# The gate product of the per-layer embedding as three fp32r products of high and low parts

### Which function is being tuned?

```python
    for i in range(DEPTH):                                 # DEPTH = 2, SEQ = 256, D_MODEL = 1024, PLE_DIM = 256
        ...                                                # mixer, then dense FFN (layer 0) or experts (layer 1)
        gate = jax.nn.sigmoid(rms_norm(h, g_ple[i]) @ ple_gate_w[i])      # 256x1024 @ 1024x1024
        h = h + (p[i] @ ple_proj_w[i]) * gate                             # 256x256 @ 256x1024
    return rms_norm(h, g_final)
```

### What does the change do?

The normalized tokens are now kept as a high and a low fp32r part, the gate weights are split slab by slab (high part by ScalarE, low part by VectorE, two slots of each), and every fp32 gate matmul becomes three fp32r matmuls: high x high, high x low, low x high. A slab of the ring is free once it is split, not once it is multiplied. The projection stays in fp32. The fp32 tile `hnT` is no longer allocated in this stage.

```diff
@@ ple_stage
-        norm = NormTurn(K, ctx, vec_at(VEC1, "g_ple", layer), K.cols1, (0, 1, 2, 3, 0, 1, 2, 3))
+        hn = hn_parts(K, ctx)
+        norm = NormTurn(K, ctx, vec_at(VEC1, "g_ple", layer), K.cols1, (0, 1, 2, 3, 0, 1, 2, 3), hn)
+        S = SplitSlabs(K, ctx, name, used=lambda n: pe(("gate", n)))
+        S.count = n_slabs
...
-                W.stream(sp, name, lambda n: pe(("gate", n if n < n_slabs - 1 else count - 1)) if n < n_slabs else pe(("proj", n_slabs - 1)))
+                W.stream(sp, name, lambda n: S.split(n) if n < n_slabs else pe(("proj", n_slabs - 1)))
...
                 def gates(i):
                     n, blocks, bank = parts[i]
-                    t.wait_ge(*W.arrived(first + n))
-                    w = W.slab(first + n, 256)
+                    arrived, w = S.ready(t, n), S.both(n)
+
+                    def ready(kt):
+                        arrived(kt)
+                        norm.ready(t, kt)
+                        if 1 <= kt <= 4:
+                            norm.turn(t, kt + 3)
+
                     for b in blocks:
-                        for kt in range(KT):
-                            if n == 0 and b == 0:
-                                norm.ready(t, kt)
-                            last = nc.tensor.matmul(K.bank[bank][:, rows(b)], K.hnT[:, kt, b * P:(b + 1) * P], w[:, kt, :],
-                                                    start=(kt == 0), stop=(kt == KT - 1))
-                            if n == 0 and b == 0 and kt + 4 < KT:
-                                norm.turn(t, kt + 4)
+                        steps = [([x[:, kt, b * P:(b + 1) * P] for x in hn[0:2]], [part[:, kt, :] for part in w]) for kt in range(KT)]
+                        last = product3(nc, K.bank[bank][:, rows(b)], steps, ready if n == 0 and b == 0 else None)
                     last.then_inc(*pe.mark(("gate", i)))
...
@@ scalar
                 norm.root(a)
+                S.high(a, 0)
                 for kt in range(KT):
-                    norm.whole(a, kt)
+                    norm.high(a, kt)
+                S.high(a, 1)
...
                 for i in every:
                     if i == count - 1:
                         squares(i - 1)
+                    S.high(a, i + 2)
                     sigmoid(i)
...
@@ vector
                 norm.sum(v)
                 norm.scales(v)
+                S.low(v, 0)
+                for kt in range(KT):
+                    norm.low(v, kt)
+                S.low(v, 1)
                 for i, (n, blocks, bank) in enumerate(parts):
+                    S.low(v, i + 2)
                     v.wait_ge(*act(("gate", i)))
```

More of the change, by code:

```diff
@@ L2474, in ple_stage @@
     norm.done()
+    S.done()
     K.h_added.advance(count)
@@ L3155, in block1 @@
                             vec_at(VEC1, "g_ffn", l), K.cols1)
-        with ExitStack() as ctx:
-            K.new_hnT(ctx)
-            if l == 1:
+        if l == 1:
+            with ExitStack() as ctx:
+                K.new_hnT(ctx)
                 moe_stage(K, T, l)
-            ple_stage(K, T, l, f"ple{l}")
+        ple_stage(K, T, l, f"ple{l}")
     row_norm_stage(K, arg["g_final"], True)
```

### What did one profiled run look like?

How to read it: one execution, slowest core, us unless ns; L and a number is a source line. 1 busy time by engine, 2 the same in 40 slices (tenths; PEclk the granted TensorE clock), 3 DMA queues, 4 the chain that set the end, 5 groups by cost and what they waited for, 6 DMA issues and landing times. The chain is left out here.

```text
span 3067.0 us, 46023 instructions
## 1 busy us (share of the span) xinstructions
PE 2870.3 (94%) x17788; PEld 2437.6 (79%) x17788; DVE 2057.7 (67%) x2992; ACT 1527.7 (50%) x2405; POOL 21.0 (1%) x22
## 2 busy tenths in 40 slices
PE   7789999978799999999999899998999999999998
PEld 7566888955677787778777788997888888988887
DVE  4443763445298889888985576667476776676566
ACT  4223433324277777777775443555343434554433
POOL 0000000010000000000000000000000000000000
PEclk9768999976899999999999999999999999999999
DMA  7301553400388889888985455533455456334451
GB/s 292 116 29 56 193 195 133 140 2 1 130 324 334 349 316 369 338 338 326 367 334 231 162 188 180 176 140 134 160 188 192 166 198 205 110 140 158 165 194 47
DMA packets 102050, 599.09 MB, mean 195 GB/s; under 512 B 23166, under 2 KB 28798, under 8 KB 32780
## 3 DMA queue, kind: packets, MB, share of 16 engines
q1 hardware_dynamic: 101900, 596.99, 51.6%
HBM read 594.04 MB, written 6.12 MB: 196 GB/s over the span
## 5 line engine op out<-in xcount | busy, mean ns | idle before, releaser
L2299 DVE TENSOR_TENSOR expert_w_low<-weight_ring,expert_w_high 128x1024 fp32r<-128x1024 f32 x528 | 631.2, 1224 | 63.9 <-ACT expert_w_high L2243 53.1
L725 PE MATMUL psum<-hnT_parts,weight_high 128*128 128x512 f32 x1760 | 620.1, 394 | 0.6
L2243 ACT ACTIVATE expert_w_high<-weight_ring 128x1024 fp32r<-128x1024 f32 x528 | 555.2, 1059 | 99.6 <-PE psum L2174 55.1
L727 PE MATMUL psum<-hnT_parts,weight_low 128*128 128x256 f32 x1760 | 493.0, 280 | 0.0
L779 DVE TENSOR_TENSOR weight_low<-weight_ring,weight_high 128x1024 fp32r<-128x1024 f32 x330 | 384.8, 1219 | 12.0 <-ACT weight_high L773 11.9
L725 PEld LDWEIGHTS psum<-hnT_parts,weight_high 128*128 128x128 f32 x1760 | 330.7, 188 | 76.0 <-DVE hnT_parts L467 1.8
L727 PEld LDWEIGHTS psum<-hnT_parts,weight_low 128*128 128x128 f32 x1760 | 331.2, 188 | 3.9
L773 ACT ACTIVATE weight_high<-weight_ring 128x1024 fp32r<-128x1024 f32 x330 | 325.0, 1046 | 8.4 <-PE psum L744 8.4
L792 ACT ACTIVATE gate_act<-gate_sum 128x256 f32<-128x256 f32 x110 | 46.0, 418 | 519.0 <-DVE gate_sum L824 519.0
L2174 PE MATMUL psum<-expert_w_high,expert_x_high 128*128 128x512 f32 x704 | 288.8, 410 | 1.9 <-DVE expert_x_low L2318 1.9
L2174 PE MATMUL psum<-expert_w_high,expert_x_low 128*128 128x512 f32 x704 | 276.5, 393 | 0.0
(11 more groups left out here) (407 smaller groups left out, 4884.5 us busy)
## 6 DMA issues: line engine op xcount, KB each, us to landing
weight_ring<-in_moe_w SPq DMA_DIRECT2D x264, 1024.0 KB, 6.8
weight_ring<-in_w_in SPq DMA_DIRECT2D x52, 1024.0 KB, 6.6
weight_ring<-in_ffn_w_gate SPq DMA_DIRECT2D x44, 1024.0 KB, 4.8
weight_ring<-in_ffn_w_up SPq DMA_DIRECT2D x44, 1024.0 KB, 6.3
weight_ring<-in_ffn_w_down SPq DMA_DIRECT2D x44, 1024.0 KB, 4.8
weight_ring<-in_ffn_w SPq DMA_DIRECT2D x33, 1024.0 KB, 4.9
weight_ring<-in_w_gate SPq DMA_DIRECT2D x24, 1024.0 KB, 4.9
weight_ring<-in_w_branch SPq DMA_DIRECT2D x24, 512.0 KB, 3.5
```

The costliest lines, as they stand in the source:

```text
L725: nc.tensor.matmul(out, hi[:, kt, :], hn[2][:, kt, :, :], start=(kt == 0), stop=(kt == KT - 1), skip_group_check=True)
L727: last = nc.tensor.matmul(out[:, 0:SEQ], lo[:, kt, :], hn[0][:, kt, :], start=False, stop=(kt == KT - 1), skip_group_check=True)
L2243: nc.scalar.activation(part(0, k, half), raw(c, k, half), ACT.Copy).then_inc(high[k].sem, 1)
L2299: nc.vector.tensor_tensor(part(1, k, half), raw(c, k, half), as_f(part(0, k, half)), ALU.subtract).then_inc(low[k].sem, 1)
```

### How long did it take before?

| | |
|---|---|
| median of 3 runs | 3067.1 us (3064.45 to 3074.77) |
| profiled execution | 3068.77 us, span 3067.0 us |
| TensorE matmuls busy (PE) | 2870.3 us, 94% |
| VectorE busy (DVE) | 2057.7 us, 67% |
| ScalarE busy (ACT) | 1527.7 us, 50% |
| granted TensorE clock, mean | 0.951 |
| DMA | 599.09 MB, mean 195 GB/s |

### What happened to the run time?

Run time stayed within half a per cent, down by 0.29%.

The changed kernel takes 3058.59 us (median of 11 runs) against 3067.1 us, a ratio of 0.9971 with a 95% interval of 0.9960 to 0.9982: between 5.5 and 12.3 us less. The prediction was 3059 us. One of the 11 runs, slow at 4557.51 us with a granted clock of 0.578, is left out of the ratio. The profiled execution took 3059.42 us, its span was 3057.6 us.

What follows compares the result with a forecast made beforehand. TensorE was taken to set the pace in the gate stage; 4.3 us saved less 0.3 us of waiting in each of two layers made 8 us less, so 3059 us, with 3053.5 to 3065 us in 8 cases of 10.

Steps and rivals of the forecast that it cites:

- The pace: Gate matmuls on TensorE: fp32 0.432 us, triple 0.355 us, saving 0.077 us a step, 4.3 us a layer over 56 steps.
- The first block: First token block of slab 0: the extra link, VectorE's low part after ScalarE's high part, eats the saving; counted as nothing.
- the wait of 0.3 us at the second slab: Slab 1 of the gate, split after the eight token tiles: a short wait for its low part, 0.3 us a layer.
- The added splitting: Gate slabs on ScalarE (1.91 us) and VectorE: together about 4.3 us a slab, against 5.7 us of products.
- the way to a slower kernel: Late two-slot splits: TensorE waits out two a layer, 17 us added, about 3076 us; slower by over 0.3% given 0.06.
- The freed ring slots: Weight ring of the gate stage: earlier free slots bring nothing, since TensorE, not the transfers, limits what follows.
- The sum: Whole kernel, both layers: 2 x (4.3 - 0.3) = 8 us less, about 3059 us, 0.26%.
- the 0.3%: Whole-kernel threshold between outcomes: faster by over 0.3% given 0.37, within it 0.57, slower by over it 0.06.

Runs made afterwards that it cites:

- the first set: The changed kernel's first measurement, beside the kernel before at 3067.1 us: 3058.59 us, ratio 0.9971.
- the second: The changed kernel measured again with no edit, beside the kernel before at 3068.29 us: 3056.81 us, ratio 0.9960.
- the variants: Changed kernel edited: three products, slabs freed late, 3060.76 us; one fp32 product, freed early, 3068.06 us; one fp32 product, freed late, 3069.56 us.
- the six traces: One trace each of the kernel before (3068.29 us) and three edited kernels (3060.76, 3068.06, 3069.56 us), two of the changed kernel (3058.59, 3056.81 us).

### Why the prediction held, and the one step of it that failed

**Main cause of the outcome.** The kernel is faster because three fp32r matmuls of 128x256 take less of TensorE than one fp32 matmul, in a stage whose gate products follow each other on TensorE almost without a pause. With all of the splitting kept and the product form alone switched, the stage in layer 0 went from 41.10 us (one fp32 product) to 36.75 us (three fp32r products) where ring slabs are freed late (a gate slab after its gate product), and from 41.10 to 36.7 us where they are freed early (after their split). That is 4.4 us in a layer. In layer 1 the stretch from the first gate product to the sums of the next norm took 35.8 us in both kernels with one fp32 product and 31.4 us in both with three fp32r products, again 4.4 us, together 8.7 us. The times of whole kernels with the same freeing differ by 8.8 us (late) and 11.2 us (early).

**The pace: right.** The prediction took 0.432 us for an fp32 matmul and 0.355 us for a triple, read from a stage that already worked in triples, so 0.077 us a step, on seven of the eight blocks. In the second half of the stage, where nothing else interferes, 32 steps went from 14.01 to 11.59 us, 0.076 us a step. The Trainium skill, page "FP8 and Floating Point Precision", section "TensorE Precision Notes", has true fp32 as four passes through the array, high and low parts multiplied with each other in all four ways, and the change issues three of these. The trace agrees with the direction and not with the plain ratio: the triple took 0.82 of the fp32 matmul (0.355/0.432), not 0.75.

**The first block: nearly right.** It was counted as no gain, because VectorE's low part is one more link ahead of each step. The first gate matmul came no later (5.32 us after the norm's sums, 5.31 before), and what the first block gave is only the rest of the sum: the stretch up to the second pair of projections gained 1.68 us; with the wait of 0.3 us at the second slab added back that is 2.0, of which 24 steps of 0.077 us are 1.85, so between 0.1 and 0.2 us fell to the first block. The extra link can be seen there: the high x low products of its last two steps start 0.65 us apart (499.82 and 500.47) where 0.35 is the pace, while VectorE was still at the low part of the last tile of tokens (499.71 to 500.19). TensorE lost 0.3 us to it, and all three traces with three products have this gap. Another 0.19 us that nobody had counted lay in the pair of projections, 3.45 to 3.26 us.

**The added splitting: right.** It was put off TensorE's path but for one wait of 0.3 us, at the second slab. A slab took ScalarE 1.91 us and VectorE 2.29 us, 4.2 us in all, where about 4.3 us had been estimated. The changed kernel shows that wait: its slab starts at 503.86, released by VectorE's low part, where the pace alone would have it at about 503.54 (the last matmul of the slab before starts at 503.42, and one takes 0.12). With the splitting kept and the product left in one fp32 matmul the stage took 41.10 us against 40.97, and the whole kernel 3069.56 us against 3068.29, which is no measurable difference (ratio 0.9992 to 1.0013). So the way to a slower kernel, two splits waited out in each layer, did not occur; the third slab, for one, was split by 508.04 in the changed kernel (VectorE from 505.75) and first needed at 512.88, since the projections lie between.

**The freed ring slots: wrong.** The prediction said that earlier freeing brings nothing, since TensorE and not the transfers limits what follows. That was argued for the weights. It missed the smaller transfer that is requested next on the same queue, the 512 KB gain row of the row norm behind the first block, and this norm has no other work to cover it. Where slabs were freed late the norm took 10.00, 9.99 and 9.97 us, where early 7.41, 7.27 and 7.69 us, whatever the product. Late, the gain row was requested 2.2 us behind the last of two slabs of 1024 KB and landed after 6.0 us; early, 12.5 us or more behind them, and landed in 3.3 to 3.7 us. The Trainium skill, page "DMA: Bandwidth & Descriptors", section "Queues, rings and completion order", says that descriptors on one DMA engine are consumed in the order of their ring. The traces fit this: a request with two megabytes just ahead of it in the same queue landed 2.3 to 2.7 us later. No run here tells whether it waited for its turn in that order or shared the transfer rate with the slabs.

**The sum.** 2 x 4.0 = 8 us was predicted. The traces give 2 x 4.3 in the stages and 2.6 in the row norm, 11.2 us. The times give 8.5 us less in the first set (interval 5.5 to 12.3) and 11.5 us less in the second. The interval of the second is 7.4 to 17.2 us. So that 3059 us met the first median within half a microsecond is partly luck: the missed 2.6 us is smaller than what these times can resolve, and the two ratios, 0.9971 and 0.9960, lie on either side of the 0.3%; the prediction gave 0.37 to a gain of more than that.

**Layer 1's stage** looks as if it gained 5.1 us, 47.92 to 42.84. The extra 0.8 us is not the change: its first pair of projections, right behind an idle wait of TensorE, ran at a partly halved clock, for 6.26 us in one trace and 5.49 us in the other, and in a second trace of the same changed kernel for 6.33 us. From the first gate matmul on, the stage gained 4.3 us there too (35.7 us before, 31.4 after).

### What carries over to other kernels?

Where a stage is bound by fp32 matmuls and ScalarE and VectorE are mostly idle, as here, three fp32r products of high and low parts can pay even though they are more instructions, provided that the splits fit under the products: here 4.2 us of splitting (1.91 + 2.29) per slab under 5.7 us of matmuls. Look for a stage of the same kernel that already works so, and take the pace from the starts of its matmuls. When a change frees a buffer earlier, ask not only whether the next large transfers were late, but which smaller, uncovered transfer is next in the same queue; it may gain. Requesting it ahead of the large ones was not tried here.

### What did the runs show of the hardware that was not expected?

The clock of TensorE around the wait for the projection weights of layer 1 came back at a different point in each trace. TensorE's first matmuls behind the wait, in the kernel before and in the changed kernel:

```profile
1665.73 6.26 PE L2404 MATMUL psum<-weight_ring,layer_params 128*128 128x256 f32 x16 [6.16 <-DMA weight_ring<-in_ple_proj_w]
1660.91 5.49 PE L2407 MATMUL psum<-weight_ring,layer_params 128*128 128x256 f32 x16 [6.15 <-DMA weight_ring<-in_ple_proj_w]
```

Stretches of the kernel before, a microsecond near the start of the projections and the whole of them (columns: stretch; us; busy of PE, PEld, DVE, ACT, POOL with counts; granted clock; DMA share; GB/s).

```profile
1666.00:1667.00 1.00, 1.00 (x3) 0.82 (x4) 0.00 (x0) 0.00 (x0) 0.00 (x0) 0.50 0.97 410
1665.73:1671.83 6.10, 6.10 (x17) 4.97 (x17) 0.00 (x0) 0.00 (x0) 0.00 (x0) 0.58 1.02 428
```

The same of the changed kernel:

```profile
1661.00:1662.00 1.00, 1.00 (x3) 0.82 (x4) 0.00 (x0) 0.00 (x0) 0.00 (x0) 0.50 1.03 434
1660.91:1666.23 5.32, 5.32 (x16) 4.37 (x17) 0.00 (x0) 0.00 (x0) 0.00 (x0) 0.66 1.01 422
```

After 6.2 us of idling the matmuls began at the lower level (0.50, which is 1.2 of 2.4 GHz) and ended at full speed (1.00 in the stretch behind them in both traces), with a mean granted clock of 0.58 in one and 0.66 in the other. The same 16 records took 6.26 us in the kernel before, 5.29 and 6.14 with one fp32 product (late, early), 5.41 with three products late, and 5.49 and 6.33 in two traces of the very same changed kernel. A stage right behind such a wait can't be compared between two single traces to better than about a microsecond.

The rest of the kernel moved about as much as the effect that was looked for: between the end of layer 0's stage and the start of layer 1's, which the variants do not touch, the six traces have 1126.1 to 1130.2 us, and all that lies outside the two stages and the row norm has 2961.7 to 2970.7 us, in no order by variant.
